# The experts' biases, split early in the mixer and passed through a scratch in DRAM

### What is the reference?

```python
def mixer(x, ...):
    ...
    ys = jnp.stack([y_fox, y_gla, y_moba], axis=2)
    up = jnp.einsum('bsnc,ncd->bsnd', ys, w_branch)
    g = jax.nn.sigmoid(gates.reshape(B, S, N_BRANCH, D_MODEL))
    merged = jnp.sum(g * up, axis=2)
    return merged @ w_out

def moe(x, w_router, b_router, w_gu, b_gu, w_dn, b_dn):
    ...
    def expert_block(args):
        xb, e = args
        h = xb @ w_gu[e] + b_gu[e]
        gate = jnp.minimum(h[:, 0::2], SWIGLU_LIMIT)
        upv = jnp.clip(h[:, 1::2], -SWIGLU_LIMIT, SWIGLU_LIMIT)
        act = (upv + 1.0) * (gate * jax.nn.sigmoid(SWIGLU_ALPHA * gate))
        return act @ w_dn[e] + b_dn[e]
```

### What does the change do?

The biases are loaded once, as 128 rows of 768 columns (a row holds a quarter of one expert's biases), among the first loads. GpSimd splits them into three parts right after its first steps and before its weight subtractions. At chunk 6 the parts are stored to a scratch in DRAM, and once the mixer's last matmul is done they are loaded from it as 96 rows of 3072 columns straight into `bias3`. The old load at chunk 19 with its wait for `pv_done`, the old split, VectorE's copy, and two waits ahead of the loads of `raw[8]` to `raw[11]` are gone; TensorE waits for the load of `bias3` in place of the copy.

```diff
--- before.py
+++ after.py
@@ -158,12 +158,12 @@
         values = at("values", [P, TT, D], F32, D0)
         mask_in = at("mask_in", [P, 8, P], F32, D0)
         cst_b_in = at("cst_b_in", [P, 4 * P + E], F32, D0 + 4096)
-        bias_f = at("bias_f", [96, 3 * D], F32, D0)
-        bias_parts = at("bias_parts", [96, 3 * D], BF16, D0 + 12288)
 
         xT_in = at("xT_in", [P, KT, T], F32, D1)
         yT_hi = at("yT_hi", [P, 6, T], F32R, D1)
         yT_lo = at("yT_lo", [P, 6, T], F32R, D1 + 12288)
+        bias_f = at("bias_f", [P, 768], F32, D1 + 16384)
+        bias_parts = at("bias_parts", [P, 3, 768], BF16, D1 + 19456)
         ln_g = at("ln_g", [P, D], F32, D1)
         ln_b = at("ln_b", [P, D], F32, D1 + 4096)
         x_tok = at("x_tok", [P, TT, D], F32, D1 + 8192)
@@ -253,6 +253,7 @@
 
         bank = [ctx.enter_context(nc.psum_tensor(f"bank{i}", [P, 512], F32)) for i in range(8)]
         x1_dram = nc.dram_tensor("x1_scratch", (T, D), F32, kind="Internal").ap()
+        bias_dram = nc.dram_tensor("bias_scratch", (3, P, 768), BF16, kind="Internal").ap()
         y_dram = nc.dram_tensor("y_scratch", (TOPK * T, D), F32, kind="Internal").ap()
 
         def sem(name):
@@ -278,8 +279,8 @@
             "score_done", "max_ready", "exp_done", "norm_done", "pT_done", "pT_read", "pv_done"))
         yT_hi_ready, yT_lo_ready = sem("yT_hi_ready"), sem("yT_lo_ready")
 
-        gate_sig, up_done, up_read, merged_ready, merged_hi_ready, merged_lo_ready, bias_split, bias_ready = (sem(n) for n in (
-            "gate_sig", "up_done", "up_read", "merged_ready", "merged_hi_ready", "merged_lo_ready", "bias_split", "bias_ready"))
+        gate_sig, up_done, up_read, merged_ready, merged_hi_ready, merged_lo_ready, bias_split, bias_out, bias_ready = (sem(n) for n in (
+            "gate_sig", "up_done", "up_read", "merged_ready", "merged_hi_ready", "merged_lo_ready", "bias_split", "bias_out", "bias_ready"))
 
         out_tile, var_ready, std_ready, shift_ready, normed, scaled, x1_ready, x1T_done, x1T_read = (sem(n) for n in (
             "out_tile", "var_ready", "std_ready", "shift_ready", "normed", "scaled", "x1_ready", "x1T_done", "x1T_read"))
@@ -443,10 +444,10 @@
                                     (mask_in[:, :, :], masks), (head_mask[:, :], cf[:, 3 * P + 16:5 * P + 16]),
                                     (norm_gb[:, :], norm_g.partition_broadcast(P))):
                         sp.dma_start(to, src).then_inc(gla_in, 16)
-                if c == 19:
-                    sp.wait_ge(pv_done, UNITS)
-                    for q in range(3):
-                        sp.dma_start(bias_f[32 * q:32 * q + 32, :], b_moe).then_inc(bias_in, 16)
+                    sp.dma_start(bias_f[:, :], b_moe.rearrange("e (c n) -> (e c) n", c=4)).then_inc(bias_in, 16)
+                if c == 6:
+                    sp.wait_ge(bias_split, 1)
+                    sp.dma_start(bias_dram.rearrange("q p n -> p q n"), bias_parts[:, :, :]).then_inc(bias_out, 16)
             sp.wait_ge(used, W_UP[-1] + 1)
             for to, src in ((x_tok[:, :, :], x), (ln_g[:, :], ln1_g.partition_broadcast(P)),
                             (ln_b[:, :], ln1_b.partition_broadcast(P)), (b_r[:, :], b_router.partition_broadcast(P))):
@@ -460,15 +461,14 @@
                 sp.dma_start(raw[c][:, :], wexp[c * P:(c + 1) * P, :]).then_inc(first.raw_in[c], 16)
             sp.wait_ge(used, N_MIX)
             sp.dma_start(w_r[:, :, :], w_router).then_inc(w_r_in, 16)
+            sp.wait_ge(bias_out, 16)
+            sp.dma_start(bias3[:, :], bias_dram.rearrange("q (e c) n -> (q e) (c n)", c=4)).then_inc(bias_ready, 16)
             for t in range(TT):
                 sp.wait_ge(x1_ready, t + 1)
                 sp.dma_start(x1_dram[t * P:(t + 1) * P, :], x1[:, t, :]).then_inc(x1_out, 16)
             sp.wait_ge(var_ready, TT)
-            sp.wait_ge(bias_split, 1)
-            for c in (8, 9, 10):
+            for c in (8, 9, 10, 11):
                 sp.dma_start(raw[c][:, :], wexp[c * P:(c + 1) * P, :]).then_inc(first.raw_in[c], 16)
-            sp.wait_ge(bias_ready, 1)
-            sp.dma_start(raw[11][:, :], wexp[11 * P:12 * P, :]).then_inc(first.raw_in[11], 16)
             for j in range(CPE):
                 if j in (4, 5):
                     continue
@@ -886,7 +886,7 @@
 
 
             pe.wait_ge(route_ready, 2)
-            pe.wait_ge(bias_ready, 1)
+            pe.wait_ge(bias_ready, 16)
             pe.wait_ge(first.gathered, 16)
             for h in range(2):
                 transposes4(first, bank[7 - h], x_rows, 512 * h)
@@ -1388,9 +1388,6 @@
             TTO(x1[:, TT - 1, :], x1[:, TT - 1, :], ln_b[:, :], ALU.add).then_inc(x1_ready, 1)
             for m in range(2):
                 place_low(0, m)
-            dve.wait_ge(bias_split, 1)
-            dve.wait_ge(used, N_MIX)
-            dve.tensor_copy(bias3[:, :], bias_parts[:, :]).then_inc(bias_ready, 1)
 
             for i, tiles in enumerate((slice(0, TT - 1), slice(TT - 1, TT))):
                 dve.wait_ge(logit_done, i + 1)
@@ -1590,6 +1587,15 @@
             pool.memset(pool_idle[:, :], 0.0).then_inc(pool_ready, 1)
             pool.wait_ge(pool_ready, 3)
 
+            pool.wait_ge(bias_in, 16)
+            step = linked(pool, bias_step)
+            for q in range(3):
+                step(pool.tensor_copy(bias_parts[:, q, :], bias_f[:, :]))
+                if q < 2:
+                    step(pool.tensor_tensor(bias_f[:, :], bias_f[:, :], bias_parts[:, q, :], ALU.subtract))
+            pool.memset(pool_idle[:, :], 0.0).then_inc(bias_split, 1)
+            pool.wait_ge(bias_split, 1)
+
             pool.wait_ge(crow_ready, 1)
             for h in range(HEADS):
                 pool.dma_start(f_k[DH:DH + 1, h, :], f_raw[h:h + 1, :]).then_inc(crow_in, 16)
@@ -1598,16 +1604,6 @@
                 pool.wait_ge(m_lo, c)
                 pool.tensor_tensor(w_lo[c % 2][:, :], raw[c % RAW_MIX][:, :], w_hi[c % 2][:, :].bitcast(F32), ALU.subtract)\
                     .then_inc(m_lo, 1)
-
-            pool.wait_ge(bias_in, 48)
-            step = linked(pool, bias_step)
-            step(pool.tensor_copy(bias_parts[:, :], bias_f[:, :]))
-            step(pool.tensor_tensor(bias_f[:, :], bias_f[:, :], bias_parts[:, :], ALU.subtract))
-            step(pool.tensor_copy(bias_parts[32:64, :], bias_f[32:64, :]))
-            step(pool.tensor_copy(bias_parts[64:96, :], bias_f[64:96, :]))
-            step(pool.tensor_tensor(bias_f[64:96, :], bias_f[64:96, :], bias_parts[64:96, :], ALU.subtract))
-            pool.tensor_copy(bias_parts[64:96, :], bias_f[64:96, :]).then_inc(bias_split, 1)
-            pool.wait_ge(bias_split, 1)
 
             for t in range(TT - 1):
                 pool.wait_ge(scaled, t + 1)
```

### Where does the old version spend its time?

How to read it: one execution, slowest core, us unless ns; L and a number is a source line. 1 busy time by engine, 2 the same in 40 slices (tenths; PEclk the granted TensorE clock), 3 DMA queues, 4 the chain that set the end, 5 groups by cost and what they waited for, 6 DMA issues and landing times.

```text
span 1708.7 us, 21684 instructions
## 1 busy us (share of the span) xinstructions
PE 1615.0 (95%) x7504; PEld 1291.2 (76%) x7505; DVE 1361.3 (80%) x1144; ACT 1039.7 (61%) x908; POOL 370.0 (22%) x235
## 2 busy tenths in 40 slices
PE   7999999699959999999999999999999999999975
PEld 6787666588747888888888888888888888888862
DVE  4644433654649999999999999999999999999965
ACT  4433334123417777777777777777777777777752
POOL 1001212600131232222322222322223222232113
PEclk9999999899859999999999999999999999999997
DMA  6211112224548999999999999999999999999736
GB/s 264 75 50 74 41 34 77 74 99 185 216 181 301 367 363 372 362 364 372 360 372 358 363 373 362 367 365 361 371 358 366 367 363 367 361 372 368 282 138 245
DMA packets 75424, 474.55 MB, mean 278 GB/s; under 512 B 12680, under 2 KB 13208, under 8 KB 22296
## 3 DMA queue, kind: packets, MB, share of 16 engines
q1 hardware_dynamic: 66040, 457.19, 70.9%
q0 software_dynamic: 9344, 16.81, 2.6%
HBM read 469.75 MB, written 20.97 MB: 287 GB/s over the span
## 4 chain that ended last, share of the span: by engine, by line
PE 87%; DVE 7%; ACT 3%; issue 2%; DMA 1%; POOL 0%; SPq 0%; POOLq 0%; ACTq 0%; DVEq 0%
PE bank L769 13%; PE bank L770 13%; PE bank L772 13%; PE bank L787 7%; PE bank L788 7%; PE bank L790 7%; PE bank L524 5%; PE bank L525 5%; PE bank L526 5%; PE bank L529 4%; PE bank L763 2%; PE bank L642 1%; DVE probs L1318 1%; PE bank L666 1%; PE bank L909 1%
## 5 line engine op out<-in xcount | busy, mean ns | idle before, releaser
L1371 DVE TENSOR_TENSOR w_lo<-raw,w_hi 128x2048 fp32r<-128x2048 f32 x382 | 862.4, 2285 | 49.8 <-ACT w_hi L1063 49.8
L1063 ACT ACTIVATE w_hi<-raw 128x2048 fp32r<-128x2048 f32 x384 | 731.7, 1914 | 145.2 <-PE bank L772 96.5
L769 PE MATMUL bank<-w_hi,xe_hi 128*128 128x512 f32 x1024 | 418.7, 409 | 1.9 <-DVE w_lo L1371 1.4
L770 PE MATMUL bank<-w_lo,xe_hi 128*128 128x512 f32 x1024 | 400.3, 391 | 0.0
L772 PE MATMUL bank<-w_hi,xe_lo 128*128 128x512 f32 x1024 | 316.6, 390 | 0.0
L769 PEld LDWEIGHTS bank<-w_hi,xe_hi 128*128 128x128 f32 x1024 | 192.9, 188 | 46.6 <-issue 1.8
L772 PEld LDWEIGHTS bank<-w_hi,xe_lo 128*128 128x128 f32 x1024 | 192.6, 188 | 41.6
L770 PEld LDWEIGHTS bank<-w_lo,xe_hi 128*128 128x128 f32 x1024 | 193.3, 189 | 37.7
L1639 POOL COPY six_now<-scatter_ix 128x1 int32 (+1 forms) x32 | 40.5, 1265 | 791.0 <-ACT y_sb L1099 791.0
L787 PE MATMUL bank<-w_hi,aT_hi 128*128 128x512 f32 x512 | 205.6, 402 | 1.5 <-DVE aT_lo L1464 1.5
L788 PE MATMUL bank<-w_lo,aT_hi 128*128 128x512 f32 x512 | 199.5, 390 | 0.0
(11 more groups left out here) (243 smaller groups left out, 1928.4 us busy)
## 6 DMA issues: line engine op xcount, KB each, us to landing
raw<-in_wexp SPq DMA_DIRECT2D x384, 1024.0 KB, 7.4
raw<-in_wmix SPq DMA_DIRECT2D x29, 1024.0 KB, 4.8
y_rows<-y_scratch SPq DMA_DIRECT2D x4, 2048.0 KB, 14.1
xT_in<-in_xT SPq DMA_DIRECT2D x4, 512.0 KB, 7.1
x_tok<-in_x SPq DMA_DIRECT2D x1, 2048.0 KB, 7.7
x_scratch<-x SPq DMA_DIRECT2D x4, 512.0 KB, 2.8
x_end<-x_scratch SPq DMA_DIRECT2D x1, 2048.0 KB, 9.3
out<-ln_t SPq DMA_DIRECT2D x4, 512.0 KB, 2.7
```

The source lines that it names most:

```text
L769: pe.matmul(banks[b][:, :], xe_hi[:, k, :], w_hi[s][:, cols[b]], start=k == 0, stop=False)
L770: pe.matmul(banks[b][:, :], xe_hi[:, k, :], w_lo[s][:, cols[b]], start=False, stop=False)
L1063: A(w_hi[j % 4][:, :], raw[j][:, :], ACT.Copy).then_inc(first.hi, 1)
L1371: TTO(w_lo[j % 4][:, :], raw[j][:, :], w_hi[j % 4][:, :].bitcast(F32), ALU.subtract)\
```

### How long did it take before?

| what | us |
|---|---|
| median of 3 runs | 1717.56 |
| profiled execution | 1710.52 |
| its span | 1708.7 |
| TensorE matmuls busy | 1615.0 (95%) |
| VectorE busy | 1361.3 (80%) |
| ScalarE busy | 1039.7 (61%) |
| GpSimd busy | 370.0 (22%) |
| load of `bias_f` issued at | 289.57 |
| VectorE's copy to `bias3`, at 468.42 | 0.95 |

### What did the forecast say?

TensorE was taken to bound the mixer where the change acts. From 1717.6 us, 18.1 us (15.8 stop, 2.3 slow matmuls) came off and 0.5 us was added: 1700.0 us, 8 times in 10 between 1695 and 1706.

### What happened to the run time?

Change in run time: -0.99%.

| | before | after |
|---|---|---|
| median of 4 runs each, us | 1717.63 | 1697.81 |
| lowest and highest, us | 1714.94 to 1719.61 | 1695.84 to 1700.05 |
| profiled execution, us | 1710.52 | 1697.45 |
| its span, us | 1708.7 | 1695.7 |

The measured ratio of the times is 0.9901, with a 95% interval of 0.9879 to 0.9923: the kernel is faster by 1.0%, 13 to 21 us.

A forecast was written before the change was run, and what follows sets the result against it.

The forecast's parts named there:

- The stop goes, and the slow matmuls behind it: Late mixer: TensorE's 15.8 us wait for chunk 18 goes, and 2.3 us of twelve slow matmuls; together 18.1 us.
- forecast margin of about 1 us: Late mixer: chunk 18 is whole near 311.1 us, about 1 us before TensorE is through with chunk 17.
- The sum given for 311.1 us: Second merge ends near 307.6, then 1.9 us on ScalarE and 2.3 us on VectorE make chunk 18 whole near 311.1.
- The first of the adds: VectorE's first merging add keeps its present length, as one GpSimd weight subtraction still overlaps it; the others fall to 0.69 us.
- The early split costs next to nothing: Start of kernel, about 20.6 us: about 0.8 us a cast, under 6 us in all; VectorE has gaps, chunk 2 wanted near 31.
- The router stage: The scratch load stands behind the router weights, on which TensorE waits 2.1 us, and may slow them; within 0.5 us.
- both new costs: The early split and the scratch load near the router weights, together taken as 0.5 us of loss.
- The expert loop moves forward as a whole: After the mixer: nothing but TensorE is waited for up to its end, so the 18.1 us pass on and experts start earlier.
- The sum: Whole kernel: 1717.6 - 18.1 + 0.5 = 1700.0 us.
- The way to the other side: Queue order, not the split, makes chunk 18 late, and new loads delay first chunks and router: 1721 us; slower, chance 0.02.
- The other half of it: New loads delay the first chunks and the router by some 4 us, part of the 1721 us case.

### Why the prediction held, and where its sizes were off

The main cause of the measured gain is that GpSimd no longer splits the biases while VectorE merges the branches. Before, GpSimd's six instructions, which read SBUF from 300.24 to 325.80 us, held VectorE's additions and subtractions with two operands in SBUF until each GpSimd instruction was through (a subtraction of 0.69 us took 5.72 to 5.79 us and ended 0.54 to 0.56 us behind GpSimd's); the low half of weight chunk 18 came at about 328 us in place of 311.5, and TensorE stood for 15.8 us. With the old bias load and its wait put back into the new kernel, but no GpSimd work, the time was 1699.51 us; with the old split put back too it was 1715.55 us, and the stop of 15.8 us was there again; with memsets of 27 us in place of the split it was 1696.02 us. The kernel before ran beside them with a median of 1713.29 us.

- **The stop goes, and the slow matmuls behind it (forecast 18.1 us: 15.8 and 2.3).** Right: the late mixer became 18.5 us shorter. The 15.8 us were read as a wait for chunk 18, which was forecast to be whole at 311.1 us and was at 311.54, with the whole run 0.5 us late by then; ScalarE's copy of the product ahead of it, released by TensorE, starts at 312.77 us, so the forecast margin of about 1 us measured 1.2 us. The sum given for 311.1 us does not come out as it is worded: 307.6 + 1.9 + 2.3 is 311.8. The 1.9 us of ScalarE do not start at the end of the merge but ahead of it (307.31 us, the merge ends at 308.13), and so the forecast time was right all the same. TensorE works through 312 to 330 us without a gap, at full clock. The first of the adds was forecast to stay long, because a weight subtraction of GpSimd is still there; it takes 2.83 us in both kernels.
- **The early split costs next to nothing (under 6 us of GpSimd in a gap of VectorE).** The three casts took 0.82, 2.77 and 0.82 us and the two subtractions 1.66 us each, 7.7 us together and so more than the 6 us. The middle cast began 0.35 us behind the start of VectorE's low half of chunk 2 (23.38 to 25.82 us) and ended 0.68 us behind its end, which fits the same exclusion the other way round. That low half came 1.4 us later than before, since chunk 2, whose load stands behind that of the biases, landed later; TensorE did not wait for it. The mixer stood 0.5 us later than before, but 0.36 us of that was there at ScalarE's first copy of xT (7.13 and 7.49 us), and the bias load was issued only at 8.33 us.
- **The router stage (forecast: the new load may slow the router weights, within the 0.5 us for both new costs).** This step failed, in its size and in its cause. The router weights came as before, with a wait of 2.15 us against 2.06, yet the stage became 2.0 us longer. It was the granted clock: 16 router products took 3.62 us at 0.50 (442.55 to 446.17 us) where they took 1.97 us at 1.00 before (460.49 to 462.46 us). Moving the load behind the stores of x1 changed none of it. So the term for both new costs was 0.5 us, and what stood against the gain measured 2.5 us (0.5 us at the start, 2.0 us here); the larger part has another cause than was given. Why the clock stands lower behind a mixer without the stop is open; it did so in all four profiled kernels without the stop, and with the stop the stage took 20.0 us once and 14.6 us once.
- **The expert loop moves forward as a whole.** Its code is untouched, and from the first gather to the end it took 1212.6 us before and 1215.6 us after, in the three runs built on the new kernel that have no stop 1213.4 to 1213.6, and in the one with the stop 1214.7. So executions of kernels without the stop differ by up to 2.2 us in a part that nothing changed; whether the change itself costs some of the 3.0 us between before and after is not shown.
- **The sum.** Forecast 1700.0 us from a median of 1717.6; measured 1697.81 us. The traces give 16.0 us up to the first gather and 13.0 us over the whole span; the medians of the two kernels differ by 19.8 us with an interval of 13 to 21. That the forecast of 17.6 us comes so near is partly chance: the missed 2.0 us of the router stage are smaller than the spread, and a second set of 13 runs of the kernel before had a median of 1713.29 us, against which the gain is 15.5 us. The kernel before alone spreads over 8.9 us in those 13 runs (1710.55 to 1719.43), more than trace and medians differ.
- **The way to the other side** (the order of the queues makes chunk 18 late, not the split) is ruled out by the run with the load and its wait of 30.4 us and no split, in which TensorE had no stop from 300 to 345 us. The other half of it, new loads that delay the first chunks and the router by some 4 us, measured 0.5 us where the merging begins (1.4 us at chunk 2, on which TensorE did not wait) and 0.1 us in the wait for the router weights.

### What carries over to other kernels?

Before work goes to GpSimd because it is idle, look at what VectorE does in that stretch: two-operand work in SBUF that comes behind a GpSimd instruction that reads SBUF (a cast or a subtraction here) waited until it was through in all the rows shown here, so a short chain on VectorE (here six instructions of 0.7 to 2.3 us) can become 16 us of a stopped TensorE. Put such GpSimd work where VectorE has gaps, or where it takes an operand from PSUM (a product took 0.68 us under a GpSimd cast), and give it all 128 rows: the five instructions on 128 rows of 768 columns took 7.7 us, the six on 96 and 32 rows of 3072 columns 25.2 us. A wait of a DMA queue of 30 us can be free; what counts is whether a chunk is missing.

### What did the runs show that was not expected?

- GpSimd's instructions are as long on 32 rows as on 96: a cast of 3072 columns took 3.09 us on 32 rows and 3.21 us on 96, a subtraction 6.33 and 6.40 us. With 768 columns on 128 rows they took 0.82 and 1.66 us. So in these rows the time, and how long VectorE is kept out, goes by columns and not by rows.
- A stage of small matmuls hangs on the granted clock far more than its 2 us of loss show: the stage with the same 96 transposes and router products took 14.6, 20.0 or 22.0 us, at a mean granted clock of 0.85, 0.59 and 0.53.
- With the old load and the old split put back into the new kernel, the shorter router stage was not a gain in full. Its logits came 11.4 us behind those of the kernel with the load alone put back, but its first gather 15.4 us behind. ScalarE had to wait 2.61 us for the last store of x1 before it made the high halves that GpSimd's two weight subtractions need; the two ran one right behind the other, 9.41 us from 476.20 us on, and VectorE's first large operation of the routing was held by the first of them:

```profile
476.27 4.98 DVE L1413 TENSOR_TENSOR chosen<-cst,ix_f 128x512 f32<-128x512 f32 x1
```

  In the kernels before and after it takes 0.69 us, as it falls into the gap between the two subtractions (475.93 to 477.60 us before, 459.97 to 461.64 us after). An earlier start can move a chain under another engine's instruction and give part of the gain back.
